# mLSTM outputs with tokens as rows, denominators as a 129th column

**Profiler page.** The page is one execution under the profiler, slowest core; times in us unless marked ns, Lnnn a source line. Parts: engine busy times, 40 slices in busy tenths (PEclk is TensorE's granted clock), DMA queues, the critical chain, the costliest instruction groups (busy, mean ns, idle before and its releaser), DMA issues. The chain is left out here.

```text
span 3784.6 us, 56145 instructions
## 1 busy us (share of the span) xinstructions
PE 3556.2 (94%) x22389; PEld 3248.6 (86%) x22389; DVE 2403.0 (63%) x4760; ACT 1594.9 (42%) x2949; POOL 714.7 (19%) x586
## 2 busy tenths in 40 slices
PE   8999999999999999999879899998899999989999
PEld 6777878999898999999778788887799999977888
DVE  6664349997768888888766677665643433455342
ACT  5555334337863333333444444443432335454231
POOL 0000004775443333333111111111000001110000
PEclk9999999999999999999889999998999999999999
DMA  3122224777889898999221222221232212212231
GB/s 123 62 67 73 89 84 136 243 238 245 266 291 342 312 354 314 339 325 339 91 75 53 63 66 65 63 61 34 69 95 90 90 46 66 64 56 79 94 100 67
DMA packets 232580, 541.98 MB, mean 143 GB/s; under 512 B 18792, under 2 KB 120936, under 8 KB 232320
## 3 DMA queue, kind: packets, MB, share of 16 engines
q1 hardware_dynamic: 128848, 355.38, 28.7%
q0 software_dynamic: 37440, 136.33, 10.1%
q10 hardware_dynamic: 66032, 46.68, 3.9%
HBM read 492.08 MB, written 46.25 MB: 142 GB/s over the span
## 5 line engine op out<-in xcount | busy, mean ns | idle before, releaser
L108 PE MATMUL bank<-Xh,wh 128*128 128x384 f32 (+3 forms) x3424 | 1166.3, 341 | 43.9 <-DVE Xl L135 21.5
L108 PE MATMUL bank<-Xl,wh 128*128 128x384 f32 (+3 forms) x3424 | 1110.9, 324 | 0.0
L108 PE MATMUL bank<-Xh,wl 128*128 128x384 f32 (+3 forms) x3424 | 1110.8, 324 | 0.0
L129 ACT ACTIVATE wh<-raw 128x1024 fp32r<-128x1024 f32 (+1 forms) x632 | 587.9, 953 | 656.2 <-PE bank L108 566.9
L135 DVE TENSOR_TENSOR wl<-raw,wh 128x1024 fp32r<-128x1024 f32 (+1 forms) x539 | 576.7, 1088 | 408.0 <-ACT wh L129 404.2
L108 PEld LDWEIGHTS bank<-Xh,wh 128*128 128x128 f32 x3424 | 659.8, 193 | 122.0 <-issue 67.9
L108 PEld LDWEIGHTS bank<-Xh,wl 128*128 128x128 f32 x3424 | 658.4, 192 | 29.5
L108 PEld LDWEIGHTS bank<-Xl,wh 128*128 128x128 f32 x3424 | 660.0, 193 | 26.7 <-issue 0.8
L135 DVE TENSOR_TENSOR H<-H,bank 128x272 f32<-128x272 f32 (+3 forms) x379 | 181.6, 483 | 332.3 <-PE bank L108 330.7
L108 PE MATMUL bank<-aah,wh 128*128 128x384 f32 x1024 | 349.7, 341 | 16.3 <-DVE wl L135 13.4
L108 PE MATMUL bank<-aal,wh 128*128 128x384 f32 x1024 | 346.7, 339 | 0.0
(11 more groups left out here) (351 smaller groups left out, 5713.4 us busy)
## 6 DMA issues: line engine op xcount, KB each, us to landing
raw<-in_u SPq DMA_DIRECT2D x128, 512.0 KB, 4.2
raw<-in_v SPq DMA_DIRECT2D x128, 512.0 KB, 5.2
raw<-in_up SPq DMA_DIRECT2D x64, 512.0 KB, 3.6
raw<-in_down SPq DMA_DIRECT2D x64, 512.0 KB, 3.5
scratch<-gb ACTq DMA_DIRECT2D x12, 2048.0 KB, 11.2
gj<-scratch SPq DMA_DIRECT2D x32, 768.0 KB, 8.3
raw<-in_w_gdn SPq DMA_DIRECT2D x48, 512.0 KB, 3.6
raw<-in_w_att SPq DMA_DIRECT2D x36, 512.0 KB, 3.5
```

What stands on the lines that cost most here:

```text
L108: return Issued(self, self.q and self.q.matmul(out, l, r, start=start, stop=stop), 1)
L129: return Issued(self, self.q.activation(out, in_, func, **kw), 1)
```

**Timings so far.**

| | us |
| --- | --- |
| device time, median of 3 runs (3784.46 to 3790.86) | 3788.64 |
| device time of the profiled execution | 3786.46 |
| its span in the profile | 3784.6 |
| TensorE (PE) busy | 3556.2 (94%) |
| weight load (PEld) busy | 3248.6 (86%) |
| VectorE (DVE) busy | 2403.0 (63%) |
| ScalarE (ACT) busy | 1594.9 (42%) |
| GpSimd (POOL) busy | 714.7 (19%) |

**Reference program.**

```python
    def step(carry, xs):            # one chunk of 64 tokens
        ...
        num = s_inter[..., None] * jnp.einsum('bhck,bhkv->bhcv', q_c, c_mat) \
            + jnp.einsum('bhij,bhjv->bhiv', w_intra, v_c)
        den = s_inter * jnp.einsum('bhck,bhk->bhc', q_c, n_vec) + jnp.sum(w_intra, axis=-1)
        h_c = num / jnp.maximum(jnp.abs(den), jnp.exp(-m_row))[..., None]
        ...
        c_mat = s_keep[..., None, None] * c_mat + jnp.einsum('bhc,bhck,bhcv->bhkv', w_end, k_c, v_c)
        n_vec = s_keep[..., None] * n_vec + jnp.einsum('bhc,bhck->bhk', w_end, k_c)
        return (c_mat, n_vec, m_new), h_c
...
    hs = chunk_mlstm(q, k, v, i_pre, jax.nn.log_sigmoid(f_pre))
    hs = rms_norm(hs, w_norm.reshape(MLSTM_HEADS, MLSTM_DV)) \
        * jax.nn.sigmoid(o.reshape(b, t, MLSTM_HEADS, MLSTM_DV).astype(jnp.float32))
    return hs.reshape(b, t, MLSTM_V_DIM).astype(h.dtype) @ w_out
```

**Patch.** The scan's operands change places: the decayed scores and queries become the weights, and the values and the state, now 129 columns wide with a column of ones (or of key sums) as the last, are streamed. Its output has (head, token) as partitions, 128 values and the denominator as columns; three chunks share one PSUM bank, and it stays in PSUM. ScalarE squares it from there with a sum along each row, denominators and sums are columns of three per group, and the quotient and the norm become one factor per row: y * rsqrt(mean(y*y) + eps * den * den), with den = max(|den|, 1). VectorE multiplies three chunks by it, TensorE transposes them, and VectorE multiplies with the norm's weight and the gate straight from PSUM. The products with ones, the copies of numerator and denominator per chunk, the logarithm and exponential of full tiles and GpSimd's product with the gate are left out.

```diff
+        SQ1, MS1, DE1 = alloc("ro", 3, 128), alloc("ms", 9), alloc("de", 9)
...
-        def divided(p, g):
-
-            do("ml_times", p, g)
-            if g < 2:
-                ml_squares(p, g)
-
-        def ml_squares(p, g):
-            key = ("mout", p, g)
-            RO1.take(key)
-            squares_ahead(key, RO1.at[key], RO1.before[key], three(flat_pair(VD1.at[p]), g), 1.0 / 128, ("mnum", p, g))
+        def rows_done(p, g):
+            do("ml_rows", p, g)
+            PA.give(("mo", p, g), ("mrow", p, g))
+
+        def turn_gate(p, g):
+            PA.take(("mt", p, g))
+            do("ml_turn", p, g)
+            PA.give(("mt", p, g), ("mog", p, g, 1))
 
         def out_ml(p):
-            def inverse(g):
-                do("rms_inv", ("mout", p, g))
-                do("times_z", ("mout", p, g))
-
-            def gate(g):
-                do("ml_gate", p, g)
-                RO1.give(("mout", p, g), ("mog", p, g, 1))
-
-            divided(p, 2)
-            sums_now(("mout", p, 0))
-            sums_now(("mout", p, 1))
+            rows_done(p, 2)
             yield 1
-            inverse(0)
-            inverse(1)
-            DEN1.give(p, ("mnum", p, 2))
+            turn_gate(p, 0)
+            yield 1
+            turn_gate(p, 1)
             yield 2
-            gate(0)
-            ml_squares(p, 2)
-            yield 1
-            gate(1)
-            sums_now(("mout", p, 2))
-            yield 1
-            inverse(2)
+            turn_gate(p, 2)
             yield 2
-            gate(2)
-            yield 1
             OX1.take(p)
...
-                PA.take(("mo", p, c))
+                if c % 3 == 0:
+                    PA.take(("mo", p, c // 3))
                 do("ml_scan", p, c)
-                PA.give(("mo", p, c), ("mden", p, c))
                 if c:
                     ST1.give((p, c), ("mo", p, c))
                 yield 1
-                if c in (3, 6, 8):
-                    do("ml_div", p, (c + 1) // 3 - 1)
-                if c in (4, 7):
-                    divided(p, c // 3 - 1)
-                if p == 3 and c in (6, 7):
-                    g = c - 6
-                    sums_now(("mout", 3, g))
-                    do("rms_inv", ("mout", 3, g))
-                    do("times_z", ("mout", 3, g))
-                if p == 3 and c in (7, 8):
-                    g = c - 7
-                    do("ml_gate", 3, g)
-                    RO1.give(("mout", 3, g), ("mog", 3, g, 1))
+                if c in (3, 6):
+                    rows_done(p, c // 3 - 1)
+                if c % 3 == 2:
+                    do("ml_stats", p, c // 3)
+                if p == 3 and c in (5, 8):
+                    turn_gate(3, c // 3 - 1)
...
         def last_third():
             yield
+            rows_done(3, 2)
             yield
             yield
-            sums_now(("mout", 3, 2))
-            do("rms_inv", ("mout", 3, 2))
-            do("times_z", ("mout", 3, 2))
+            turn_gate(3, 2)
             yield
-            yield
-            do("ml_gate", 3, 2)
             for e in range(2):
                 do("ml_split", 3, e, 1)
             yield
 
         room_at = base + 19072
-        ROOM[1] = room_at, more_room(("up1", "down1"), 1, 3, (("mo", 3, 8), ("msn", 3, 7), ("mnum", 3, 2)), room_at)
...
-                pe.mm(ps[:, 0:128], KE1.at[p][:, c, :], BV1.at[p][:, c, :])
-                pe.mm(ps[:, 128:256], KE1.at[p][:, c, :], ONES).then_inc("msn", p, c)
+                pe.mm(ps[:, 0:129], KE1.at[p][:, c, :], BV1.at[p][:, c, 0:129]).then_inc("msn", p, c)
 
             def ml_scan(p, c):
-                g = c // 3
-                ps = PS[clear(pe, PA, ("mo", p, c))]
+                g, n = divmod(c, 3)
+                ps = PS[PA.at["mo", p, g]] if n else PS[clear(pe, PA, ("mo", p, g))]
                 pe.wait_ge("mw", p, g)
                 pe.wait_ge("mbv", p, g)
                 if c:
                     pe.wait_ge("mqe", p, g)
                     pe.wait_ge("mst", p, c - 1)
-                bv, dd, ec = BV1.at[p][:, c, :], DD1.at[p][:, c, :], EC1.at[p][:, c, :]
-                for x, o in ((bv, 0), (ONES, 128)):
-                    i = pe.mm(ps[:, o:o + 128], x, dd, True, c == 0)
-                    if c:
-                        i = pe.mm(ps[:, o:o + 128], ST1.at[p, c][:, o:o + 128], ec, False, True)
+                o = ps[:, 132 * n:132 * n + 129]
+                i = pe.mm(o, DD1.at[p][:, c, :], BV1.at[p][:, c, 0:129], True, c == 0)
+                if c:
+                    i = pe.mm(o, EC1.at[p][:, c, :], ST1.at[p, c][:, 0:129], False, True)
                 i.then_inc("mo", p, c)
+
+            def ml_turn(p, g):
+                ps = PS[clear(pe, PA, ("mt", p, g))]
+                pe.wait_ge("mrow", p, g)
+                for n in range(3):
+                    i = pe.tr(ps[:, n * 128:(n + 1) * 128], flat_pair(VD1.at[p])[:, 3 * g + n, :], IDENT)
+                i.then_inc("mtr", p, g)
...
+                st = clear(dv, ST1, (p, c + 1))[:, 0:129]
+                ps = PS[PA.at["msn", p, c]][:, 0:129]
                 dv.wait_ge("msn", p, c)
                 if c == 0:
                     dv.tcopy(st, ps).then_inc("mst", p, 0)
                     return
                 dv.wait_ge("mst", p, c - 1)
-                dv.stt(st, ST1.at[p, c], LB1[:, c, p:p + 1], ps, ALU.mult, ALU.add).then_inc("mst", p, c)
-
-            def ml_div(p, g):
-                den = DEN1.at[p]
-                dv.wait_ge("mden", p, 3 * g + 2)
-                dv.ts(three(den, g), three(den, g), 1.0, None, ALU.max).then_inc("mdv", p, g)
-
-            def ml_times(p, g):
-                v2, den = flat_pair(VD1.at[p]), DEN1.at[p]
-                dv.wait_ge("mdinv", p, g)
-                dv.tt(three(v2, g), three(v2, g), three(den, g), ALU.mult).then_inc("mnum", p, g)
-
-            def ml_gate(p, g):
-                r3 = RT.at["mout", p, g][:, 0:384].rearrange("p (c x) -> p c x", c=3)
+                dv.stt(st, ST1.at[p, c][:, 0:129], LB1[:, c, p:p + 1], ps, ALU.mult, ALU.add).then_inc("mst", p, c)
+
+            def ml_stats(p, g):
+                d, m = DE1[:, 3 * g:3 * g + 3], MS1[:, 3 * g:3 * g + 3]
+                dv.wait_ge("mden", p, g)
+                dv.ts(d, d, 1.0, None, ALU.max).then_inc("mdv", p, g)
+                dv.wait_ge("mdv", p, g)
+                dv.stt(d, d, EPS, d, ALU.mult, ALU.mult).then_inc("mdeps", p, g)
+                dv.wait_ge("mdeps", p, g)
+                dv.wait_ge("mmean", p, g)
+                dv.tt(m, m, d, ALU.add).then_inc("mvar", p, g)
+
+            def ml_rows(p, g):
+                dv.wait_ge("mrinv1", p, g)
+                dv.tt(three(flat_pair(VD1.at[p]), g), mo3(p, g)[:, :, 0:128],
+                      MS1[:, 3 * g:3 * g + 3].unsqueeze(2).to_broadcast([128, 3, 128]), ALU.mult).then_inc("mrow", p, g)
+
+            def ml_turn(p, g):
+                t3 = PS[PA.at["mt", p, g]][:, 0:384].rearrange("p (c x) -> p c x", c=3)
                 og = ZM.at[p].rearrange("p h (c i) -> p c h i", c=9)
+                dv.wait_ge("ml_in", p, 5, 1, 0)
+                dv.wait_ge("mtr", p, g)
                 for d in range(2):
-                    dv.wait_ge("mrz", p, g, d)
-                    dv.stt(og[:, 3 * g:3 * g + 3, d, :], VD1.at[p][:, 3 * g:3 * g + 3, d, :], col("mln", 2 * p + d),
-                           r3[:, :, d * 64:d * 64 + 64], ALU.mult, ALU.mult).then_inc("mog", p, g, d)
+                    z = og[:, 3 * g:3 * g + 3, d, :]
+                    dv.stt(z, t3[:, :, d * 64:d * 64 + 64], col("mln", 2 * p + d), z, ALU.mult, ALU.mult).then_inc(
+                        "mog", p, g, d)
...
-                ac.copy(three(bv, g), ps3(PS[PA.at["mvt", p, g]])).then_inc("mbv", p, g)
-
-            def ml_scan(p, c):
-                den = clear(ac, DEN1, p)
-                ps = PS[PA.at["mo", p, c]]
-                ac.wait_ge("mo", p, c)
-                ac.copy(flat_pair(VD1.at[p])[:, c, :], ps[:, 0:128]).then_inc("mn", p, c)
-                ac.act(den[:, c, :], ps[:, 128:256], ACT.Abs).then_inc("mden", p, c)
-
-            def ml_div(p, g):
-                den = three(DEN1.at[p], g)
-                ac.wait_ge("mdv", p, g)
-                ac.act(den, den, ACT.Ln).then_inc("mdln", p, g)
-                ac.wait_ge("mdln", p, g)
-                ac.act(den, den, ACT.Exp, scale=-1.0).then_inc("mdinv", p, g)
+                if p < 2 and g == 0:
+                    ac.copy(bv[:, :, 128:129], ONES[:, 0:9].unsqueeze(2)).then_inc("mone", p)
+                ac.copy(three(bv, g)[:, :, 0:128], ps3(PS[PA.at["mvt", p, g]])).then_inc("mbv", p, g)
+
+            def ml_stats(p, g):
+                if p:
+                    ac.wait_ge("mrow", p - 1, g)
+                ac.wait_ge("mo", p, 3 * g + 2)
+                ac.act(DE1[:, 3 * g:3 * g + 3], mo3(p, g)[:, :, 128], ACT.Abs).then_inc("mden", p, g)
+                if p or g:
+                    ac.wait_ge("mmean", *((p, g - 1) if g else (p - 1, 2)))
```

(49 more changed lines are left out.)

**Forecast.** The prediction took TensorE's queue to bound the mLSTM layer: 22.2 + 7.7 - 3.9 = 26 us of work, plus 5 of 17.7 us of waits, made 31 us off. It expected 3758 us, between 3743 and 3774.

**Outcome.** The edit saved 1.1% of the run time.

The changed kernel took 3746.77 us (median of 4 runs, 3741.40 to 3751.64) against 3789.10 us for the kernel before on the same chip: a ratio of 0.9887, 95% interval 0.9876 to 0.9899, that is 42 us (38 to 47) faster.

A forecast was written before the change was run, and what follows sets the result against it.

The forecast's parts named there:

- the 200 records of the products that go: In TensorE's queue: half the state's products and those with ones go, 200 records at 111 ns, 22.2 us saved.
- The prediction's 7.7 us off and 3.9 us on: On TensorE: twelve sums of squares go, saving 7.7 us; 36 added transposes at 109 ns each cost 3.9 us.
- 17.7 us of waits: TensorE's waits before the change: 10.5 us for ScalarE's squares and 7.2 us for the last pair's split output.
- only 5 of them: Of TensorE's 17.7 us of waits, 5 us were counted as saved, with less work to hide the last pair's scan.
- The doubt behind the small number: With less TensorE work to hide the last pair's scan, only 5 of 17.7 us of waits were counted as saved.
- the shorter chain: Before the transposes: columns of three replace full tiles, and the transposes wait in turn; no separate size given.
- the prediction's way to end slower: TensorE runs out of free PSUM banks for 3 us per group: 36 us back, 3794 us; chance of slower 0.02.

**Why the prediction was right in direction and range, and too small.**

**The main cause.** The mLSTM layer runs at the pace of TensorE's queue, and the change took work out of it (27.5 us between two fixed points of the traces, the scan's first keys and the last sum of squares behind the layer; about 26 of them at equal clock) and waits out of it (24.4 us down to 7.6). Both count: 44.3 us between these points, 42 us in the measured time.

**The work of the products.** The prediction put the 200 records of the products that go (a float32 product is two) at 111 ns each, 22 us. With 192 records of the same kind put back into the changed kernel, 17 us of the gain went (9 to 24); with 200 left out of the kernel before, it was 17 us faster (10 to 23). The traces are finer. With what the lower clock cost taken off, which is an estimate from the clock of stretches of 5 us, the 192 records added 21.5 us of work and the 200 took 22.2 us, 112 and 111 ns each. This step held. It was right because it priced what a record adds to a full queue, not its duration: the removed groups are 38.6 us of busy time by their rows (half of 24.7, 13.9 and 12.4). All the rows' busy times, 38.6 + 10.2 for the sums less 6 for the new transposes, would say 43 us where 27.5 us of work went. The Trainium skill, "Perfetto Trace Analysis", section "Identifying the Most-Contended Engine", says that the busy share of matmuls is no good measure of how close a kernel is to its roofline, since pipelined instructions look smaller in the trace. These traces agree that busy time misleads, and here it does so by overstating what leaving a group out saves.

**Sums of squares and transposes.** The prediction's 7.7 us off and 3.9 us on were not run by themselves. Together with the products they make 26 us, and the work at equal clock went down by 26.0 us. The closest comparison is with the kernel before without those products, without the wait for the squares, with the chain on 3 columns and without GpSimd's product: it still has the sums and lacks the new transposes, and by the same estimate its work is 3.0 us more than the changed kernel's, where the prediction has 3.8. A new transpose lasts nearly like an old one: 72 records with a mean of 279 ns, a few of them at the lower clock, against 36 of 273 ns. The Trainium skill, "TensorE: Matmul & The Clock Gate", section "Part 4: PE-mode transpose", gives about 275 ns for a bf16 transpose of 128x128 in one kernel's context; these float32 ones read about the same.

**The waits, where the prediction failed.** It saw 17.7 us of waits, for ScalarE's squares and for VectorE's split of the last pair's output, and credited the change with only 5 of them, as less TensorE work would expose the last pair's scan. No such stop appeared: the waits for squares (10.5 us) went and that for the split fell from 7.2 to 1.0 us, 16.7 of the 17.7. Of the others, that for VectorE's additions to `H` fell from 5.9 to 4.8, that for its `dd` (decays and scores) from 0.8 to none, and two are new, 1.4 us for a weight split and 0.4 us of the transposes. All waits together fell by 16.8 us. This term was mis-sized by 12 us, and that is nearly all of the distance from the forecast 3758 us to the measured 3747 us.

The doubt behind the small number was not idle: with the products alone left out the waits grew by 3.3 us, and with the squares' wait alone removed the kernel was only 4 us faster, because TensorE then waited 6.2 us for VectorE one step on. The prediction named the shorter chain but gave it no size, and it did not look at what stands in VectorE's queue ahead of the gate, the product that the last pair's output needs. With the chain's maximum, logarithms and exponentials on 3 columns instead of 384, the kernel before was 11 us faster (6 to 16), and 6.5 us by its trace. With that, the missing products and the missing wait together it was 26 us faster (20 to 32), and 17.2 us of waits were left, 7.1 of them for the split. There VectorE's queue has two weight splits, 2.36 us together, ahead of the gate, which starts 2.4 us after its factor is ready (3.7 us with GpSimd's product left out as well); in the changed kernel they come behind it. This last point is read from the traces, and no run changed the order alone.

**What did not carry the gain.** 72 copies put back on ScalarE, with a stop at every chunk, made no difference in time (3748 us against 3747, with an uncertainty of some 8 us). Their trace has 3.4 us more of waits, made up by a shorter time at the lower clock, so a few us for them are not excluded. Leaving out GpSimd's product as well, on top of the products, the squares' wait and the long steps of the chain, moved the time by 6 us, within the uncertainty, and the trace by 0.7 us, so it is not shown to matter. And the prediction's way to end slower, a shortage of PSUM banks as one is held for three chunks, shows nowhere: from 3200 to 3300 us TensorE was busy without a gap, and of its waits from 3150 to 3430 us only the transposes' 0.4 us are for VectorE's step that frees such a bank.

**What stays open.** How much of the 16.8 us is owed to shorter steps and how much to the order of the queues is only bounded. Products, squares' wait and long steps taken out of the kernel before together gave 26 us where the single ones sum to 32, a difference within their uncertainty. With GpSimd's product left out too, 16.7 us of waits were left against 7.6 in the changed kernel; these 9.1 us went with the order, the copies per chunk and what else differs, and were not split further. With 2.1 us more in each group's chain the changed kernel took 3750 us, not clearly slower, though the profiled execution had 8.2 us more of waits.

**What to carry to other kernels.**

Price a product that is to go by what it adds in a full queue (the busy time of back-to-back records less the duration of the first), and then look at the waits of the same stage: they are a second term that can be as large. Before two traces are compared for work, take off what the lower clock cost in each: here that changed the price of a record from 101 to 111 ns. Taking a wait away while the chain behind it stays can move it to the next step, as half of it did here. When the chain itself shrinks to a few columns, price its waits too and do not write them off (here 16.7 of 17.7 us went), and read from the queues of the helping engines what stands ahead of the step that TensorE needs.

**What the runs showed of the hardware.**

Turning a product so that 129 columns are streamed instead of 128 left its duration as it was, 274 ns. Row sums that ScalarE takes along with its squares are not free: each leaves a second instruction, 36 of them of about 213 ns beside squares of about 278 ns.

```profile
L132 ACT ACTIVATE ro<-bank x36: 272/278/296, 3173.5 to 3349.5; 128x128 f32<-128x128 f32 x36
L132 ACT ACTIVATION_READ_ACCUMULATOR ro<-bank x36: 204/213/229, 3173.6 to 3349.6; 128x1 f32 x36
```

The granted clock fell to its lower level (1.2 of 2.4 GHz) for some microseconds in several places, and the spacing of records went from 118 to 213 ns there. These are two rows of 10 us of the changed kernel (busy us, instructions, mean clock, DMA): the first holds such a stretch, and the number of instructions falls with the clock although TensorE is always busy. Its last wait ahead of it was the 0.4 us for the rows, at 3313.9 us.

```profile
3320.00:3330.00 10.00, 10.00 (x57) 0.66 0.17 52
3330.00:3340.00 10.00, 9.96 (x87) 1.00 0.18 54
```
